# Products of the middle stage issued in two halves

**Profiler page.** One profiled execution on the slowest core, in us unless ns is written; L12 is line 12 of the kernel. 1 busy time (PEld: TensorE's weight loads), 2 busy tenths in 40 slices (PEclk: granted clock), 3 DMA queues, 4 the chain that ended last, 5 costly groups with the idle time before them and its releaser, 6 DMA issues.

```text
span 801.8 us, 16944 instructions; the slowest of 8 cores (788.6 to 801.8 us)
## 1 busy us (share of the span) xinstructions
PE 713.9 (89%) x5366; PEld 398.2 (50%) x5366; DVE 351.9 (44%) x984; ACT 385.3 (48%) x736; POOL 226.3 (28%) x594
## 2 busy tenths in 40 slices
PE   0787996888989998898889889898899999999987
PEld 0333553445655555555555545554444444666643
DVE  2465765415354443545454374646122223322233
ACT  3345644476676666766556656664422210333300
POOL 2042432503161504425151143234222210222200
PEclk9998997999999999999989999999899999999999
DMA  8935996372240404404040120005940028200057
GB/s 180 214 116 141 229 231 146 115 100 45 24 55 2 54 1 55 53 3 53 2 54 2 19 43 2 1 2 81 183 118 2 1 71 269 68 1 1 1 155 252
DMA packets 42118, 63.00 MB, mean 79 GB/s; under 512 B 20144, under 2 KB 26416, under 8 KB 40624
## 3 DMA queue, kind: packets, MB, share of 16 engines
q0 software_dynamic: 24432, 25.33, 22.1%
q1 hardware_dynamic: 17600, 36.60, 14.1%
HBM read 69.29 MB, written 17.83 MB: 109 GB/s over the span
## 4 chain that ended last, share of the span: by engine, by line
PE 72%; ACT 8%; issue 6%; DMA 5%; DVE 5%; POOL 1%; SPq 1%; DVEq 0%; ACTq 0%; POOLq 0%
PE psall L717 15%; PE psall L965 7%; PE psall L738 7%; PE psall L815 7%; PE psall L944 7%; PE psall L950 7%; PE psall L976 7%; PE psall L774 5%; ACT TMP L1068 4%; PE psall L854 3%; DMA v_p<-TMP 2%; DMA OAB<-x_p 2%; PE psall L779 1%; PE psall L823 1%; DVE TMP L1402 1%
## 5 line engine op out<-in xcount | busy, mean ns | idle before, releaser
L1068 ACT ACTIVATE TMP<-psall,btab 128x768 bf16<-128x768 f32 (+2 forms) x204 | 164.4, 828 | 74.2 <-PE psall L774 42.7
L815 PE MATMUL psall<-KVQ,TMP 128*128 128x129 bf16 x1088 | 96.7, 222 | 23.5 <-ACT TMP L1068 14.0
L717 PE MATMUL psall<-WB,XNT 128*128 128x512 bf16 (+1 forms) x408 | 100.1, 390 | 2.7 <-DVE WA L1352 0.7
L738 PE MATMUL psall<-WA,XNT 128*128 128x512 bf16 (+1 forms) x408 | 99.4, 401 | 3.1 <-ACT TMP L1029 3.1
L1451 DVE SCALAR_TENSOR_TENSOR TMP<-TMP,psall 128x512 f32<-128x512 f32 (+2 forms) x80 | 47.3, 595 | 117.1 <-PE psall L965 64.2
L815 PEld LDWEIGHTS psall<-KVQ,TMP 128*128 128x128 bf16 x1088 | 70.8, 99 | 54.1 <-issue 43.6
L1651 POOL TENSOR_TENSOR KVQ<-TMP 128x512 bf16<-128x512 f32 (+2 forms) x40 | 43.0, 1077 | 154.3 <-DVE TMP L1451 154.3
L1138 ACT ACTIVATE TMP<-psall,smalls 128x512 f32<-128x512 f32 (+2 forms) x40 | 24.5, 613 | 114.1 <-PE psall L944 82.2
L738 PEld LDWEIGHTS psall<-WA,XNT 128*128 128x128 bf16 (+1 forms) x408 | 40.8, 103 | 52.1 <-issue 13.3
L774 PE MATMUL psall<-KVQ 64*128 64x384 bf16 (+2 forms) x408 | 65.8, 319 | 0.0
L976 PE MATMUL psall<-WA,KVQ 128*128 128x512 bf16 (+1 forms) x272 | 59.1, 379 | 2.2 <-POOL KVQ L1651 2.1
(11 more groups left out here) (152 smaller groups left out, 1117.6 us busy)
## 6 DMA issues: line engine op xcount, KB each, us to landing
KVQ<-x_p SPq DMA_DIRECT2D x16, 512.0 KB, 5.0
WB<-w_in POOLq DMA_DIRECT2D x7, 1024.0 KB, 13.2
OAB<-x_p SPq DMA_DIRECT2D x12, 512.0 KB, 6.6
y_p<-KVQ SPq DMA_DIRECT2D x24, 256.0 KB, 3.6
k_p<-TMP SPq DMA_DIRECT2D x16, 256.0 KB, 4.2
v_p<-TMP SPq DMA_DIRECT2D x16, 256.0 KB, 4.3
WA<-ck POOLq DMA_DIRECT2D x8, 512.0 KB, 6.2
WA<-cv POOLq DMA_DIRECT2D x32, 128.0 KB, 5.9
```

The costliest lines, as they stand in the source:

```text
L717: ins = e.matmul(banks[bk][0:nt, :], lhsT=XNT[:, kc_, c0:c0 + nt], rhs=Wt[:, kc_, :], start=(kc_ == 0), stop=(kc_ == 7))
L738: ins = e.matmul(banks[bk][0:nt, :], lhsT=XNT[:, c, c0:c0 + nt], rhs=Wt[:, c, :], start=(c == 0), stop=(c == 7))
L815: ins = e.matmul(banks[4 + c][:, qi * 129:(qi + 1) * 129], lhsT=p[:, c * 384 + qi * 128:c * 384 + (qi + 1) * 128], rhs=V[:, j - 1, h, 0:12 ...
L1068: ins = e.activation(out=p[:, 0:768].rearrange("p (c n) -> p c n", c=2)[:, :, c0:nq], in_=two[:, :, c0:nq], func=AF.Exp, bias=btab[:, col: ...
```

**Old kernel.**

| | before |
|---|---|
| median of three runs | 798.71 us |
| profiled execution, its time | 803.38 us |
| its span on the slowest core | 801.8 us |
| spans of the eight cores | 788.6 to 801.8 us |
| TensorE busy | 713.9 us (89%) |
| ScalarE busy | 385.3 us (48%) |
| VectorE busy | 351.9 us (44%) |
| GpSimd busy | 226.3 us (28%) |
| chain that ended last: TensorE / ScalarE / VectorE | 72% / 8% / 5% |

**Computes.**

```python
h = rmsnorm(x, norm_g) @ w_in            # 1024 columns in, 6144 out
qa, ka, va, za, qb, kb, vb, zb, ga, gb = split(h)
oa = diff_attn_prompt(qa, ka, va, ...)   # 4 heads, softmax over two 64-wide halves
ob, r_p = retention_prompt(qb, kb, vb, log_g)   # chunkwise recurrence
oa = rmsnorm(oa, subln_g) * (1 - lam_init) * silu(za)
ob = rmsnorm(ob) * silu(zb)
m = sigmoid(ga) * (oa @ w_oa) + sigmoid(gb) * (ob @ w_ob)
y = x + m @ w_out
```

**Patch.** The products `za`, `rk`, `rv` and `rz` become two plan steps each, with four of the eight matmuls in each. The first half takes the bank; the second ends the accumulation and signals. The planner may put the scores or the values of an attention step between the two halves, and no other fill; before any other fill is put, the open second half is put first. The `za` products that must stand at a fixed place are still completed at once. Beside that the planner's estimate of when the sums' banks are free again after a unit of the attention rises by 0.6 us.

```diff
+SUMS_US = 0.6
...
+        if kind in self.HALVED and args[-1] == 0:
+            on("pe", self.PE_US[kind] / 2, at("bank", args[1]))
+            return
+        if kind in self.HALVED:
+            args = args[:-1]
         b, bk = args[0], args[-1]
-        product = on("pe", self.PE_US.get(kind, 0.38) * self.part((kind, *args)), *self.inputs((kind, *args)), at("bank", bk))
+        if kind in self.HALVED:
+            product = on("pe", self.PE_US[kind] / 2)
+        else:
+            product = on("pe", self.PE_US.get(kind, 0.38) * self.part((kind, *args)), *self.inputs((kind, *args)),
+                         at("bank", bk))
...
+    HALVED = ("za", "rk", "rv", "rz")
...
-        return [self.made.get(("exp", u, j), 0.0), self.made.get("sums", 0.0) if j == self.unit_steps(u)[0] else 0.0]
+        return [self.made.get(("exp", u, j), 0.0), self.made.get("sums", 0.0) + SUMS_US if j == self.unit_steps(u)[0] else 0.0]
...
         def put(f):
+
             nonlocal filled
+            go_on()
+            if f[0] in self.HALVED:
+                begun.append((*f, self.bank("f")))
+                step(*begun[0], 0)
+                filled += cost(f) / 2
+                return
...
+        def go_on():
+
+            nonlocal filled
+            if begun:
+                kind, b, bk = begun.pop()
+                step(kind, b, bk, 1)
+                filled += cost((kind, b)) / 2
+                if kind == "za" and not gates:
+                    self.add("load_gates0")
...
             settle()
+            if begun:
+                go_on()
+                return True
...
-        def mm_tm(bk, b, Wt):
+        def mm_tm(bk, b, Wt, half):
             c0, nt = blk_info(b)
-            for kc_ in range(8):
+            for kc_ in range(4 * half, 4 * half + 4):
                 ins = e.matmul(banks[bk][0:nt, :], lhsT=XNT[:, kc_, c0:c0 + nt], rhs=Wt[:, kc_, :],
                                start=(kc_ == 0), stop=(kc_ == 7))
...
-        def rk(b, bk):
-            take(bk, "khat", b)
-            need("w", "rk", 0)
-            mm_tm(bk, b, Wrk).then_inc(up("fill_mm", "rk_mm", b), 1)
+        def rk(b, bk, half):
+            if half:
+                mm_tm(bk, b, Wrk, 1).then_inc(up("fill_mm", "rk_mm", b), 1)
+            else:
+                take(bk, "khat", b)
+                need("w", "rk", 0)
+                mm_tm(bk, b, Wrk, 0)
```

More of the change, by code:

```diff
@@ L329, in middle @@
         self.made = {}
-        later, floats, order_a = [], [], []
+        later, floats, order_a, begun = [], [], [], []
         filled = stepped = 0.0
@@ L350, in put @@
                 later.append(("gated_b", f[1]))
-            if f[0] == "za" and not gates:
-                self.add("load_gates0")
             if f[0] not in ("oa", "rb", "ct"):
                 filled += cost(f)
+        def go_on():
[6 more added lines that the diff above has]
+                    self.add("load_gates0")
         def emit(item):
@@ L457, in middle @@
         first_gates = [(self.gate_order()[i], i) for i in range(2)]
-        while base or floats or later or gates:
+        while base or floats or later or gates or begun:
             if not put_next(0.1):
@@ L842, in ct, with za @@
             ins.then_inc(up("fill_mm", "ct", g, i), 1)
[L844 to L847, removed]
+        def za(b, bk, half):
+            if half:
+                mm_tm(bk, b, Wz, 1).then_inc(up("fill_mm", "za_mm", b), 1)
+            else:
+                take(bk, "sza", b)
+                need("w", "z", 0)
+                mm_tm(bk, b, Wz, 0)
         def rq(g, h, bk):
@@ L856, in rq, with rv, rz @@
             ins.then_inc(up("fill_mm", "rq_mm", g, h), 1)
-        def rk(b, bk):
-            take(bk, "khat", b)
-            need("w", "rk", 0)
-            mm_tm(bk, b, Wrk).then_inc(up("fill_mm", "rk_mm", b), 1)
[L863 to L871, removed]
+        def rk(b, bk, half):
+            if half:
+                mm_tm(bk, b, Wrk, 1).then_inc(up("fill_mm", "rk_mm", b), 1)
+            else:
+                take(bk, "khat", b)
+                need("w", "rk", 0)
+                mm_tm(bk, b, Wrk, 0)
+        def rv(b, bk, half):
+            if half:
+                mm_tm(bk, b, Wrv, 1).then_inc(up("fill_mm", "rv_mm", b), 1)
+            else:
+                take(bk, "vb", b)
+                need("w", "rv", 0)
+                mm_tm(bk, b, Wrv, 0)
+        def rz(b, bk, half):
+            if half:
+                mm_tm(bk, b, Wrz, 1).then_inc(up("fill_mm", "rz_mm", b), 1)
+            else:
+                take(bk, "szb", b)
+                need("w", "rz", 0)
+                mm_tm(bk, b, Wrz, 0)
         def rt(b, bk):
@@ L986, in tensor_program @@
                 do[kind](*args)
-    tanh_order = [(s[0], s[1]) for s in steps if s[0] in ("za", "rz")]
+    tanh_order = [(s[0], s[1]) for s in steps if s[0] in ("za", "rz") and s[3]]
     silu_key = {"za": "sza", "rz": "szb"}
@@ L1089, in gate_tanh, with za, rz @@
                          ).then_inc(up("tanh", what + "_th", b), 1)
-        def za(b, bk):
+        def za(b, bk, half):
+            if half == 0:
+                return
             gate_tanh("za", "za_mm", b, bk)
-        def rz(b, bk):
+        def rz(b, bk, half):
+            if half == 0:
+                return
             gate_tanh("rz", "rz_mm", b, bk)
@@ L1105, in rq, with rv @@
             e.activation(out=qbT[:, h, 0:nq], in_=banks[bk][:, 0:nq], func=AF.Copy).then_inc(up("qbT", "qbT", g, h), 1)
-        def rv(b, bk):
+        def rv(b, bk, half):
+            if half == 0:
+                return
             nt = blk_info(b)[1]
@@ L1624, in load_gates0, with rz @@
         def load_gates0():
-            e.wait_ge(*at("za_mm", [s[1] for s in steps if s[0] == "za"][-1]))
+            e.wait_ge(*at("za_mm", [s[1] for s in steps if s[0] == "za" and s[3]][-1]))
             load_gate(0)
-        def rz(b, bk):
+        def rz(b, bk, half):
+            if half == 0:
+                return
             if b == 16:
```

**Predicted.** TensorE's stream was taken to bound the kernel: 5 to 6 us won at exp and 3 to 4 at sums, less some 3 of new waits, net about 6, so 798.7 - 6 = 793 us, 785 to 801 in 8 of 10 cases.

**Effect.** The kernel now needs 0.98% more time.

The changed kernel takes 807.8 us (median of four runs, 807.54 to 809.0) against 798.25 us of the kernel before (median of four, 797.03 to 799.28): the ratio is 1.0098, with a 95% interval of 1.0071 to 1.0126. It is slower by 9.6 us, and the forecast was 793. In some executions of any kernel here a die's cores run at a lower clock and take longer; times and ratios leave these out, and of the traces only that of the halves alone is of such an execution, disturbed behind its attention.

The account below looks back on a forecast made before the run.

Parts of the forecast that it names:

- TensorE's stream sets the pace in the middle: From about 230 to 565 us TensorE is busy 44.0 to 45.8 us of each 50; only its waits can be won.
- The 5 to 6 us to be won: Between 250 and 560 us, 5 to 6 of the 11.0 us that values wait for their own step's exp become covered.
- the one on the sums: Between 250 and 560 us, 3 to 4 of the 10.2 us of waits for VectorE to empty the previous unit's sums are covered.
- A whole product covers an exp twice over and leaves nothing for the next step: In the attention, a product takes 1.89 us against an exp's 0.90; a half, some 0.95 us, is about one exp.
- New waits: Some 3 us lost: products end later for khat, vb and the retention's chain, and fill spent in one place is missing elsewhere.
- The way to the other side: Stretched retention chain leaves fill after the attention: 5 to 6 us more there against 2 won, 802 us; slower 0.17.

**Why the prediction was wrong.**

The main cause: with the products cut, TensorE waits longer at the starts of the attention's units (a unit is one head and one group of query blocks). There it must wait until VectorE has emptied the sums of the unit before, some 1.9 us, and a whole product of 1.89 us could cover that. TensorE's idle time between the end of a unit and the next unit's first values rose from 16.1 to 21.0 us a core, which is all of the 4.9 us by which its idle time in the attention rose. Two things lengthen these waits: TensorE has less work there (46.9 us in sum at the 23 starts behind prompt units, 50.9 before), since halves went ahead of the units' last values, and VectorE begins the emptying later (16.5 us behind the last values in sum, 12.8 before), among other things because the silu of a product stands ahead of it in VectorE's order (on one core at five of these starts, at three before). With VectorE's emptying cut short in both orders, the attention of the two kernels differed by 2.1 us instead of 6.4.

Point by point:

- That TensorE's stream sets the pace in the middle, and that only its waits can be won or lost, was right: VectorE and ScalarE stayed near half and two thirds busy, and the loss stands in TensorE's idle time and clock. The prediction took the stretch to begin at about 230 us; the attention begins at 161.
- The 5 to 6 us to be won of 11.0 us of waits for exp between 250 and 560 us were right in direction and too large: there the waits fell by 3.1 us, to 7.9. Over the whole attention they fell from 16.8 to 11.8 us a core. A half of 1.02 us does cover an exp of 0.90.
- The step that failed was the one on the sums: "of the 10.2 us for sums 3 to 4" were to be covered, because the 0.6 us that the change adds to the planner's estimate of when the sums are empty would send more fill to the starts of units. Between 250 and 560 us these waits rose from 10.2 to 13.6 us instead. Over the whole attention the waits for a prompt unit's sums rose from 10.6 to 15.5 us (with the cache units' sums, from 12.8 to 15.8). The prediction took the two parts of the change as two gains, and left out what a product's end brings ahead of the emptying on VectorE. The two parts pull against each other: the halves alone, with the 0.6 us taken out, brought the waits for the sums to 22.1 us and the attention to 403.7 us, so the 0.6 us only mends part of what the halves do. Counted from the orders at the planner's costs, the mean fill at a start went from 1.89 us to 1.48 with the halves alone, and to 1.78 with both.
- Behind this stands a misreading of the timeline. "A whole product covers an exp twice over and leaves nothing for the next step" took the surplus of a product for waste. At the end of a unit that surplus was what covered the next, longer wait. At one start, before, a product of eight matmuls and a small one stood there and the values followed almost at once; after, four matmuls and the small one stood there, and TensorE waited 1.38 us.
- New waits were set at some 3 us. The fill's waits for silu to empty its bank went from 0.8 to 8.4 us a core. Inside the units this took back what exp had given. They are not the main cause: with the sums' emptying cut short in both orders they stayed at 7.9 us, and the attention of the two kernels still came within 2.1 us (the medians of the times within 0.2).
- The clock was not in the sum. The attention ran 13.7 us a core at 1.2 GHz instead of 7.7, with waits of TensorE ahead of each fall, from one of 2.57 us down to two of 0.30 and 0.58 us close together; on one core the granted clock was 0.57 in the 8 us around the end of the wait of 2.57 us and behind it. The Trainium skill, page "TensorE: Matmul & The Clock Gate", section "Part 1: The HAM clock gate", says that the clock follows how busy TensorE has lately been and has two levels; the trace agrees, with 1.0 and 0.5 as its only levels. With VectorE's emptying cut short the changed order ran 4.7 us at the lower clock.
- The way to the other side that the prediction named, retention work left over when the attention is done, did happen, but as the smaller part: the stretch from the last values to the first product with `w_oa`, which opens the output, rose from 13.6 to 16.6 us, and 1.1 us of that came back later.

On core 5 after, TensorE's timeline in that stretch shows it; L956 and L959 are the retention's last output, L987 and L993 the first gate products:

```profile
558.35 1.01 PE L967 MATMUL psall<-ident,OAB 128*128 128x128 bf16 x8 [2.09 <-DVE r L1364]
559.97 0.26 PE L956 MATMUL psall<-WA,TMP 128*128 128x128 bf16 x1 [0.61 <-ACT OAB L1174]
...
560.77 3.44 PE L987 MATMUL psall<-XNT,WA 128*128 128x512 bf16 x8
564.05 1.89 PE L993 MATMUL psall<-XNT,WA 128*128 128x512 bf16 x8
```

Eight matmuls of a gate product take 3.44 us behind the two waits and 1.89 us once the clock is back. Before, the gate products followed the last values at once, at full clock.

What stays open: how much of the loss the lower clock makes by itself (the runs that shortened the waits also shortened it), how the smaller work and the later beginning share the waits (by an estimate from the two traces, start by start, some 2 and 4 us of the 6.4 us more at starts behind prompt units), and which small edit of the planner would keep the 5.0 us won at exp without the loss. Issuing whole products at the starts did not (ratio 1.0165): TensorE's work there rose to 53.2 us, but the emptying began as late as in the change (16.5 us).

**What to carry to other kernels.**

Finer pieces of filler work fit short waits better, but a fixed order has long waits too, and coarse pieces cover those by their very surplus: before cutting them, count what then stands in front of the longest recurring wait, on TensorE and in the order of the engine that it waits for. Look at the idle time by place (here: starts of units, and inside them), not by the total of a wait's name, since a gain in one place and a loss in another hide each other. And where an order is made by a planner, test a cause by shortening a cost in both orders rather than by making a third order: here the planner's 0.6 us alone, with whole products, left the attention's time unchanged up to 278 us and then lost 7.5 us in two units.

**What the runs showed of the hardware that was not expected.**

A wait of TensorE of 2.57 us, with small matmuls and a wait of 0.38 us ahead of it, went with a fall of the clock to the lower level: 0.57 granted from 406 to 414 us on core 5, where the wait ended at 407.99, with six matmuls of the values at 0.81 us instead of 0.50. The same place in the order before had a wait of 1.85 us, and there the clock fell on two of the eight cores (on core 5 too, at 0.79 over the same window), while after it fell on all eight. So 0.7 us more in one wait went with a much dearer stretch behind it; no run changed that one wait alone. At another start after (core 5 at 442 to 444 us), waits of 0.48, 0.19 and 0.95 us close together stood ahead of a fall on all eight cores too.
